# Sample states in turns of two samples and two heads, with matmuls that alternate between two groups of 32 partitions

## The diff under test

The 16 units of sample state stay, but a unit is now two samples, `b` and `b + 4`, with two heads each. The two samples' rows lie in neighbouring groups of 32 partitions, and the order of the four matmuls is head by head with the samples alternating, so that each matmul uses another group of partitions, and another bank, than the one before it. VectorE's additions, the eight matmuls on the old state, ScalarE's copy and the order of the state in DRAM (made and undone on the host) follow. The sizes and counts of instructions and DMAs are the same.

```diff
+def unit_samples(u):
+
+    b = 8 * (u // 8) + u // 2 % 4
+    return b, b + 4
+
+
+def unit_heads(u):
+    return 2 * (u % 2), 2 * (u % 2) + 1
...
         def sample_state(bq):
-            rows = slice(32 * (bq // 4), 32 * (bq // 4) + 32)
             ps = [fresh(pe, "Ss", (bq, 0)), fresh(pe, "Ss", (bq, 1))]
...
-            for h in range(4):
-                done = pe.matmul(ps[h // 2][:, (h % 2) * 256:(h % 2) * 256 + 256],
-                                 lhsT=kdm4[rows, bq % 4, col(h)], rhs=vbf_s[rows, hsl(h)],
-                                 start=(h % 2 == 0), stop=True, skip_group_check=True)
+            for h in unit_heads(bq):
+                for i, b in enumerate(unit_samples(bq)):
+                    rows = slice(32 * (b // 4), 32 * (b // 4) + 32)
+                    done = pe.matmul(ps[i][:, (h % 2) * 256:(h % 2) * 256 + 256],
+                                     lhsT=kdm4[rows, b % 4, col(h)], rhs=vbf_s[rows, hsl(h)],
+                                     start=(h % 2 == 0), stop=True, skip_group_check=True)
             done.then_inc(Ss_pe, 1)
             ps = fresh(pe, "oTs", bq)
             pe.wait_ge(Sbf_act, bq + 1)
-            for b in range(8):
-                done = pe.matmul(ps[:, b * 8:b * 8 + 8], lhsT=Sb_bf[bq % 2][:, b // 2, (b % 2) * 128:(b % 2) * 128 + 128],
-                                 rhs=qTt_s[:, b // 2, 8 * bq:8 * bq + 8], start=True, stop=True)
+            for n in range(8):
+                h, b = unit_heads(bq)[n // 2 % 2], unit_samples(bq)[n // 4]
+                done = pe.matmul(ps[:, n * 8:n * 8 + 8], lhsT=Sb_bf[bq % 2][:, n // 2, (n % 2) * 128:(n % 2) * 128 + 128],
+                                 rhs=qTt_s[:, h, 8 * b:8 * b + 8], start=True, stop=True)
             done.then_inc(oS_pe, 1)
...
         def sample_oT(bq):
             act.wait_ge(oS_pe, bq + 1)
-            act.activation(out=oT_s[:, :, 8 * bq:8 * bq + 8],
-                           in_=banks[bk("oTs", bq)][:, 0:64].rearrange("p (a b) -> p a b", a=8), func=AF.Copy).then_inc(oTs_act, 1)
+            j, x, m = bq % 2, bq // 8, 8 * (bq // 2 % 4)
+            act.activation(out=oT_s[:, 4 * j:4 * j + 4, 64 * x:64 * x + 64].rearrange("p q (i m) -> p i q m", i=2)[:, :, :, m:m + 8],
+                           in_=banks[bk("oTs", bq)][:, 0:64].rearrange("p (i q t) -> p i q t", i=2, q=4),
+                           func=AF.Copy).then_inc(oTs_act, 1)
...
         def sample_state(bq):
...
-            for h in range(4):
-                s_ps = banks[bk("Ss", (bq, h // 2))][:, (h % 2) * 256:(h % 2) * 256 + 256]
-                dve.scalar_tensor_tensor(out=Sb[bq % NSB][:, h, :], in0=Sb[bq % NSB][:, h, :], scalar=elast[:, h, bq:bq + 1],
+            for n in range(4):
+                h, b = unit_heads(bq)[n % 2], unit_samples(bq)[n // 2]
+                s_ps = banks[bk("Ss", (bq, n // 2))][:, (h % 2) * 256:(h % 2) * 256 + 256]
+                dve.scalar_tensor_tensor(out=Sb[bq % NSB][:, n, :], in0=Sb[bq % NSB][:, n, :], scalar=elast[:, h, b:b + 1],
                                          in1=s_ps, op0=ALU.mult, op1=ALU.add).then_inc(Ss_dve, 1)
```

More of the change, by code:

```diff
@@ L1878 @@
         m["x"] = np.ascontiguousarray(xc.reshape(NT, 128, 8, 128).transpose(0, 3, 2, 1).reshape(NT, 128, D))
-        m["st"] = np.ascontiguousarray(state_gla[0, 16 * c:16 * (c + 1)].transpose(0, 2, 1, 3).reshape(16, DK, H * DV))
+        m["st"] = np.ascontiguousarray(state_gla[0, 16 * c:16 * (c + 1)].reshape(2, 2, 4, 2, 2, DK, DV)
+                                       .transpose(0, 2, 3, 5, 1, 4, 6).reshape(16, DK, H * DV))
         in_maps.append(m)
@@ L1886 @@
     st_p = np.stack([outs[c]["stp"].reshape(DK, H, DV).transpose(1, 0, 2) for c in range(NCORES)], axis=0)[None]
-    st_s = np.concatenate([outs[c]["sts"].reshape(16, DK, H, DV).transpose(0, 2, 1, 3) for c in range(NCORES)], axis=0)[None]
+    st_s = np.concatenate([outs[c]["sts"].reshape(2, 4, 2, DK, 2, 2, DV).transpose(0, 4, 1, 2, 5, 3, 6)
+                           .reshape(16, H, DK, DV) for c in range(NCORES)], axis=0)[None]
     v_s = np.concatenate([outs[c]["vs"].reshape(16, 8, D) for c in range(NCORES)], axis=0)[None]
```

## What the kernel has to compute

```python
def step(state, inp):
    qi, ki, vi, ai = inp
    cum = jnp.cumsum(ai, axis=2)
    ...
    o_inter = jnp.einsum('bhtd,bhdv->bhtv', qi * jnp.exp(cum), state)
    last = cum[:, :, -1:, :]
    k_dec = ki * jnp.exp(last - cum)
    new_state = jnp.exp(last[:, :, 0, :])[..., None] * state + jnp.einsum('bhsd,bhsv->bhdv', k_dec, vi)
    return new_state, o_intra + o_inter
```

## Where the time went without the edit

| | before |
|---|---|
| time, median of 3 runs | 601.38 us |
| profiled execution: its own time | 602.73 us |
| profiled execution: span of the slowest core (core 6) | 601.2 us |
| spans of the 8 cores | 596.5 to 601.2 us |
| TensorE matmul busy | 582.8 us, 97% of the span |
| VectorE, ScalarE, GpSimd busy | 71%, 56%, 36% |
| DMA, mean over the span | 131 GB/s |

### Profiler output for the unedited kernel

The page is one execution under the profiler, slowest core; times in us unless marked ns, Lnnn a source line. Parts: engine busy times, 40 slices in busy tenths (PEclk is TensorE's granted clock), DMA queues, the critical chain, the costliest instruction groups (busy, mean ns, idle before and its releaser), DMA issues.

```text
span 601.2 us, 20172 instructions; the slowest of 8 cores (596.5 to 601.2 us)
## 1 busy us (share of the span) xinstructions
PE 582.8 (97%) x7458; PEld 466.8 (78%) x7458; DVE 427.6 (71%) x962; ACT 337.6 (56%) x683; POOL 213.6 (36%) x239
## 2 busy tenths in 40 slices
PE   6799999999999999999999999999999999999995
PEld 4446987766777667777777988888888888888884
DVE  2675587777777777777556887777777777777764
ACT  3587483876667748674656344444444444444442
POOL 1003401422333123321444234444454444444423
PEclk8899999999999999999999999999999999999998
DMA  8999903546756777734557840012122121222011
GB/s 234 334 307 271 182 3 125 185 154 173 197 157 164 181 218 177 266 123 80 106 120 157 177 141 32 35 67 71 61 78 71 68 70 63 77 70 69 37 73 71
DMA packets 26433, 78.85 MB, mean 131 GB/s; under 512 B 2977, under 2 KB 5665, under 8 KB 26338
## 3 DMA queue, kind: packets, MB, share of 16 engines
q1 hardware_dynamic: 18864, 66.60, 33.7%
q0 software_dynamic: 6784, 10.49, 11.8%
q10 hardware_dynamic: 690, 0.48, 0.3%
HBM read 61.30 MB, written 26.74 MB: 146 GB/s over the span
## 4 chain that ended last, share of the span: by engine, by line
PE 93%; ACT 1%; issue 1%; DVE 1%; DMA 1%; POOL 0%; DVEq 0%; ACTq 0%; SPq 0%; POOLq 0%
PE ps L450 50%; PE ps L443 29%; PE ps L617 1%; PE ps L508 1%; DMA main<-x 1%; PE ps L681 1%; PE ps L582 1%; PE ps L592 1%; PE ps L600 1%; PE ps L585 1%; PE ps L502 1%; PE ps L624 1%; PE ps L705 1%; PE ps L529 1%; PE ps L519 1%
## 5 line engine op out<-in xcount | busy, mean ns | idle before, releaser
L450 PE MATMUL ps<-main 128*128 128x128 bf16 x5440 | 321.0, 220 | 0.1
L450 PEld LDWEIGHTS ps<-main 128*128 128x128 bf16 x5440 | 311.4, 98 | 5.2 <-issue 0.5
L443 PE MATMUL ps<-main 128*128 128x512 bf16 x816 | 189.3, 382 | 2.8 <-DVE main L1264 2.4
L443 PEld LDWEIGHTS ps<-main 128*128 128x128 bf16 x816 | 76.8, 98 | 87.2 <-issue 7.0
L1110 ACT ACT_TABLE_LOAD x16 | 20.5, 1283 | 120.5 <-DVE main L1484 120.5
L1746 POOL TENSOR_TENSOR main<-main 128x1024 bf16<-128x1024 f32 x13 | 30.7, 2364 | 154.6 <-ACT main L1009 154.6
L1773 POOL TENSOR_TENSOR main<-main 128x512 f32<-128x512 f32 x16 | 20.4, 1275 | 108.4 <-ACT main L1126 108.4
L1063 ACT ACTIVATE main<-ps 128x256 bf16<-128x256 f32 x64 | 23.6, 385 | 48.8 <-PE ps L585 48.8
L1768 POOL TENSOR_TENSOR main<-main 128x512 bf16<-128x512 f32 x33 | 42.1, 1280 | 19.9 <-DVE main L1538 12.8
L1736 POOL TENSOR_TENSOR main<-main 128x512 f32<-128x512 f32 x30 | 38.4, 1280 | 22.5 <-ACT main L999 22.5
L1480 DVE BATCH_NORM_STATS2 main<-ps 128x6 f32<-128x512 f32 x34 | 23.6, 698 | 30.4 <-PE ps L443 30.4
(11 more groups left out here) (134 smaller groups left out, 773.7 us busy)
## 6 DMA issues: line engine op xcount, KB each, us to landing
main<-w_gla SPq DMA_DIRECT2D x24, 512.0 KB, 9.5
main<-x SPq DMA_DIRECT2D x17, 512.0 KB, 5.4
main<-st SPq DMA_DIRECT2D x16, 512.0 KB, 5.0
x_kept<-main SPq DMA_DIRECT2D x16, 512.0 KB, 6.2
sts<-main SPq DMA_DIRECT2D x16, 512.0 KB, 5.7
main<-w_cmlp POOLq DMA_DIRECT2D x32, 256.0 KB, 8.1
main<-x_kept SPq DMA_DIRECT2D x16, 512.0 KB, 4.0
y<-main SPq DMA_DIRECT2D x15, 512.0 KB, 2.9
```

What stands on the lines that cost most here:

```text
L443: done = pe.matmul(ps[:, 0:512], lhsT=hT[:, kt, :], rhs=w3[:, kt, c0:c0 + 512], start=(kt == 0), stop=(kt == 7))
L450: done = pe.matmul(ps[:, col(r)], lhsT=w3[:, kt, c0 + r * 128:c0 + r * 128 + 128], rhs=hT[:, kt, :], start=(kt == 0), stop=(kt == 7))
```

## Forecast, written ahead of the run

TensorE, never idle from about 111 to 249 us, was taken as the bound; 0.19 us saved in each of 16 units, 3.0 us, off 601.4 gives 598.4, taken as 598.5 us, range 597.6 to 601.0.

## Timing with the edit

About level: a run takes 0.2% less time than it did.

| | before | after |
|---|---|---|
| time, median of 20 runs | 601.88 us | 600.64 us |
| ratio to before, 95% interval | | 0.998 (0.9971 to 0.9989) |
| profiled execution: its own time | 602.73 us | 602.09 us |
| profiled execution: span of the slowest core | 601.2 us | 600.5 us |
| spans of its 8 cores | 596.5 to 601.2 us | 593.6 to 600.5 us |

The kernel became faster by 0.2%, 1.24 us by the medians; the forecast was 598.5 us. (Runs in which one die ran at a clearly lower clock are left out of all ratios, but not of the medians.)

The account below looks back on a forecast made before the run.

Parts of the forecast that it names:

- matmuls of two groups of partitions overlap: In a unit's four sample-state matmuls, neighbours in different 32-partition groups and banks run side by side: two 0.11 us streams, not four.
- The size per unit: On TensorE, a unit's block of four sample matmuls lasts 0.41 us in place of 0.60, saving 0.19 us.
- The offset: Between the starts of two sample matmuls running side by side: 0.03 us, giving starts at 0, 0.03, 0.11 and 0.14 us.
- a split by columns: Decay projection: eight 128-column matmuls into four groups of 32 output partitions take 0.23 us, starting 0.03 us apart.
- the rival costs: Sample matmuls: row groups still take turns, 601.4 us (same, 0.15); or each group change costs 0.1 us, 606 us (slower, 0.07).
- So what TensorE's queue gives back there should come off the end: From about 111 to 249 us TensorE is never idle, others have slack, so its 3.0 us saving shortens the whole time.
- Alternation: Order of a unit's four matmuls: the change lets neighbours lie in different partition groups, so pairs overlap, saving 0.19 us.

## Looking back

### Why the prediction was wrong

The prediction said that TensorE's matmuls for a unit of sample state shrink from 0.54 us because pairs in two groups of 32 partitions overlap, that this saves 0.19 us a unit and 3.0 us in all, and that all of it comes off the end: 598.5 us. Measured were 600.64 us against 601.88, a gain of 1.24 us.

**That matmuls of two groups of partitions overlap: right.** With two samples in a unit, the four matmuls start at 0, 3, 120 and 122 ns, against 0, 120, 229 and 339 ns before. With four matmuls in one group and only the banks in turn they still start 0.11 us apart. The Trainium skill, TensorEngine Tiling (Array Packing), Tiling Modes, says that different tiles of the array can load weights and multiply in parallel; the trace agrees, at 3 ns between starts.

**The size per unit: a little low.** The offset was borrowed from a split by columns, 0.03 us; it is 0.003 us. A unit saves 0.54 - 0.32 = 0.22 us, and from first to last sample matmul a core that isn't held up saves 136.7 - 133.2 = 3.5 us, not 3.0.

**That the rival costs stay away: right.** Changes of group cost nothing that the trace shows; the step to the next full-size matmul is 0.20 us from the last start both before and after.

**"So what TensorE's queue gives back there should come off the end": wrong, and this is the step that failed.** It comes off on most cores and not on the slowest, which sets the time. The argument was that TensorE is never idle there and the other engines have slack. It left out SyncE's queue of transfers. In the six steps of the loop in which it loads states, that queue waits for three landings a step and needed some 20 us a step: 20.6 us on the slowest core before (stores of the x tile at 109.4 and, six steps later, 232.7 us), 20.8 us on the slowest core after. TensorE needed 18.8 us before and needs 18.4 us now. The queue was thus slower than TensorE already, and over these steps used up the lead with which the x tiles were loaded. That was so on every core: a step of the queue took 19.8 to 20.6 us over the eight cores before and 19.7 to 20.8 us after. Before, the lead just sufficed: on the slowest core ScalarE waited 8.0 us in all for x tiles, and TensorE didn't wait. This row was there to be read:

```profile
ACT main L999 <- DMA main<-x: 8.0, 3, 3.6
```

With TensorE 0.4 us faster a step, the lead runs out on some cores. In the profiled execution after the change it ran out on the two where the queue's step was longest, 20.6 and 20.8 us: TensorE, which needs a PSUM bank that ScalarE frees only behind the late x tile, waited 3.4 us on core 6 and 2.2 us on core 2, the two slowest of the eight, and on core 6 the mean granted clock was 0.59 over the next 4 us. Core 6 took 489.8 us from its first sample matmul to its end; cores that weren't held up took 484.5 to 485.1 us. The difference, about 5 us, is the wait and what the low clock cost. A gain on one core is no gain in the time unless every core has it. By the medians over the runs behind the ratios for which the spans of the cores are known, the middle core's span fell from 598.7 to 595.5 us, by 3.2 us, and the slowest core's only from 600.0 to 599.0 us.

**The main cause, shown.** The gain was made on TensorE, and on the slowest core it was given back by the wait for transfers. With the same change, and the queue's state loads issued one unit later so that it hardly waits for a state's store to land, the kernel took 598.32 us where the kernel before took 601.72 us beside it, ratio 0.9939 (0.9921 to 0.9957): a gain of 3.4 us, nearly three times that of the change alone. TensorE was held up on none of the eight cores. The same later loads without the change gave 601.16 us, ratio 0.9983 (0.9967 to 0.9998), so they are not good for 3.4 us by themselves, and the two edits together bring more than the sum of each alone (0.2% and 0.17% against 0.61%). The later loads also move the transfers in time, so some landings came sooner and others later; how much of the gain is due to that isn't shown. What also stays open is why landings are slower on one core than on another, and which; it was another pair of cores when the changed kernel was profiled again.

**Alternation, which the argument took as needed, isn't.** With both matmuls of one sample first and then both of the other, the unit still took 0.33 us and the kernel 600.71 us, ratio 0.9978 (0.9958 to 0.9998). That both groups occur within the four is enough.

### What to carry to other kernels

On a program over several cores, a saving on the bound engine counts only if the slowest core has it too: look, in the trace before, for an engine that already waits a little for a transfer, and compare the period of the issuing queue (from one issue of a line to the next) with the period of the bound engine. A queue that stops for each landing before it issues the next load has a speed of its own, here the sum of its landings; issue such a load one turn later, when its slot is mostly free already (here the waits for state stores to land fell from 74.3 to 5.0 us on one core). For matmuls with few input rows, place them in different groups of 32 partitions; their order within a handful didn't matter here.

### What the runs showed of the hardware

- Two matmuls of 32 partitions x 256 columns in different groups of partitions, with different banks, start 3 ns apart and run together; in one group they start 110 to 120 ns apart, also when each writes another bank than the one before it.
- By its start times, TensorE began a matmul of a free group ahead of an earlier one whose group was busy: starts at 0, 6, 119 and 126 ns with two of one group first in the program. The Trainium skill, TensorE: Matmul & The Clock Gate, Part 3, states that matmuls start in the order of the program and only weight loads are pulled ahead. The trace speaks against this here, as far as times alone can tell.
- A wait of 3.4 us on TensorE was followed by a mean granted clock of 0.59 over the next 4 us.
